# A two-layer diffusion block on eight cores: the last output projection in two passes, other segment tiles, the mixer's weights loaded in other pieces and at another place

## What was changed

The last segment's output projection runs in two passes: first the tile of 512 columns over all 8 blocks, then the two tiles of 256 over the blocks in reverse order, the very last piece split into two of 128 columns; three weight slots are used there, and five weight blocks are loaded again. The final norm of the first tile moves into the second pass. Segments of 1152 columns are cut into 512, 384, 256 in place of 512, 512, 128. The mixer's input matrix is kept in three pieces (k and v, u, q) with places of their own. On the last tile of a mixer all u blocks and pool blocks come first and the q projections last, and the loads of the output matrix are recorded between the two; the attention half of that matrix gets a place where the band table and the u blocks were.

```diff
-def subtiles(n, step=512):
+def subtiles(n):
     out, off = [], 0
-    while off < n:
-        m = min(step, n - off)
+    for m in {1280: (512, 512, 256), 1152: (512, 384, 256), 1024: (512, 512)}[n]:
...
+        wo_s += [at_x(2560, BF16, [NJ, 128])]
...
-        WIN = at_x(0, BF16, [8, 1280])
+        WINu, WINq, WINk = at_x(8192, BF16, [8, 512]), at_x(0, BF16, [8, 512]), at_x(16384, BF16, [8, 256])
...
-        WOUT = at_x(20480, BF16, [8, D])
+        WOUTp, WOUTa = at_x(20480, BF16, [4, D]), at_x(32768, BF16, [4, D])
...
+                def wo_load(d):
+                    slot = cnt["o"] % 3
...
-            return [lambda i=i: piece(i) for i in range(4)]
+            return [lambda w=w, c=c, i=i: piece(w, c, i) for (w, c) in ((WINk, 1024), (WINu, 0), (WINq, 512)) for i in range(2)]
...
+                if u_first:
+                    return steps + [vstep] + us + u_last + qs
...
-                    [lambda: cs_load(1536, 512)] + s3 + [wout_load],
+                    [lambda: cs_load(1536, 512)] + s3[:-4] + [wout_load] + s3[-4:],
...
+        def final_tail(c0, sts, wo_load, out_step):
+            (i0, o0, n0), (i1, o1, n1), (i2, o2, n2) = sts
+            m = n2 // 2
...
+            held = {}
+            for d in range(8):
+                held[d] = wo_load(d)
+                out_step(d, i0, o0, n0, held[d])
+                rows[0][d]()
+            side = products(0, o0, n0, 0, 3)
+            back = list(range(7, -1, -1))
+            for j, d in enumerate(back[:6]):
+                w = held[d] if j < 3 else wo_load(d)
+                out_step(d, i1, o1, n1, w)
+                if side:
+                    side.pop(0)()
+                out_step(d, i2, o2, n2, w)
+                for i in (1, 2, 3):
+                    rows[i][j]()
+            wa, wb = wo_load(1), wo_load(0)
+            for j, d, w in ((6, 1, wa), (7, 0, wb)):
+                out_step(d, i1, o1, n1, w)
+                rows[1][j]()
+            out_step(1, i2, o2, n2, wa)
+            rows[2][6]()
+            rows[3][6]()
+            out_step(0, i2, o2, m, wb)
+            rows[2][7]()
+            out_step(0, i2, o2 + m, m, wb, m)
+            rows[3][7]()
+            for i, o, n, x0 in ((1, o1, n1, 3), (2, o2, m, 7), (3, o2 + m, m, 11)):
+                for t in products(i, o, n, x0, 4):
+                    t()
```

More of the change, by code:

```diff
@@ L477, in build @@
         gate_l = [alloc(F32, [3, 8, 2]) for _ in range(2)]
-        epsb = alloc(F32, [2])
+        epsb = alloc(F32, [1])
         psc = alloc(F32, [4])
@@ L503, in build @@
         nset = [(acc, accb, rstd), (at_x(104704, F32, [512]), at_x(106752, BF16, [512]), at_x(107776, F32, [512])),
-                (at_x(0, F32, [512]), at_x(2048, BF16, [512]), at_x(3072, F32, [512]))]
-        stage = [at_x(8192 + 4096 * i, F32, [2, 512]) for i in range(3)] + [at_x(20480 + 2048 * i, F32, [2, 256]) for i in range(8)]
-        WIN = at_x(0, BF16, [8, 1280])
+                (at_x(0, F32, [128]), at_x(512, BF16, [128]), at_x(768, F32, [128])),
+                (at_x(1280, F32, [128]), at_x(1792, BF16, [128]), at_x(2048, F32, [128]))]
+        stage = ([at_x(8192 + 4096 * i, F32, [2, 512]) for i in range(3)] + [at_x(20480 + 2048 * i, F32, [2, 256]) for i in range(4)]
+                 + [at_x(28672 + 1024 * i, F32, [2, 128]) for i in range(8)])
+        WINu, WINq, WINk = at_x(8192, BF16, [8, 512]), at_x(0, BF16, [8, 512]), at_x(16384, BF16, [8, 256])
         WPR = at_x(8192, BF16, [4, D])
@@ L661, in mod_dots, with rstd_steps @@
             return tasks
-        def rstd_steps(c0, n, sq_eng="act", add_eng="dve", ns=0):
+        def rstd_steps(c0, n, sq_eng="act", add_eng="dve", ns=0, back=False):
             acc, accb, rstd = nset[ns]
             def step(k):
-                h = hT.at(k, slice(c0, c0 + n))
+                h = hT.at(7 - k if back else k, slice(c0, c0 + n))
                 a = acc.at(slice(0, n))
@@ L806, in in_steps, with ffn @@
             return load_to, [lambda j=j: step(j) for j in range(NJ)]
-        def ffn(l, f, i_norm, segs, extra=(), pre=(), last_seg_extra=(), skip_first_norm=False, tail_side=(), lead=0, last_tiles=None):
+        def ffn(l, f, i_norm, segs, extra=(), pre=(), last_seg_extra=(), skip_first_norm=False, tail_side=(), lead=0, last_tiles=None, tail=None):
             curp["par"] = l % 2
@@ L853, in ffn, with out_step @@
                 main = []
-                def out_step(d, ti, off, n, w):
+                def out_step(d, ti, off, n, w, lo=0):
                     bk = banks([4, 5, 0, 1, 2, 3])
                     b = bk.v(0, 0, n)
-                    g = gTt[ti].at(slice(None), slice(0, n))
+                    g = gTt[ti].at(slice(None), slice(lo, lo + n))
                     S.mm(lambda: [(b.ap, w.ap[:, j, :], g.ap[:, j, :], j == 0, j == NJ - 1) for j in range(NJ)],
@@ L861, in out_step @@
                     resid(bk, c0 + off, n, i_norm, d)
+                def wo_load(d):
+                    slot = cnt["o"] % 3
+                    cnt["o"] += 1
+                    w = wo_s[slot]
+                    S.dma("pool", "wo%d" % slot, w.ap, wo[l, f, d].rearrange("p (j c) -> p j c", j=NJ), writes=[w.at()], nbytes=1441792)
+                    return w
+                if tail and si == len(segs) - 1:
+                    tail(c0, sts, wo_load, out_step)
+                    continue
                 for d in range(8):
@@ L881, in win_load, with piece @@
         def win_load(l):
-            def piece(i):
-                w = WIN.at(slice(2 * i, 2 * i + 2))
-                S.dma("pool", "win%d" % i, w.ap, win[l, :, 2 * i:2 * i + 2, :], writes=[w], nbytes=1310720)
-            return [lambda i=i: piece(i) for i in range(4)]
+            def piece(w, c, i):
+                v = w.at(slice(4 * i, 4 * i + 4))
+                m = v.ap.shape[-1]
+                S.dma("pool", "win%d_%d" % (c, i), v.ap, win[l, :, 4 * i:4 * i + 4, c:c + m], writes=[v], nbytes=2048 * m)
+            return [lambda w=w, c=c, i=i: piece(w, c, i) for (w, c) in ((WINk, 1024), (WINu, 0), (WINq, 512)) for i in range(2)]
         def cs_load(c0, n):
@@ L900, in mix_head @@
             par, curp["par"] = curp["par"], l % 2
-            steps = win_load(l)[:1] + [lambda: cs_load(0, 512)] + win_load(l)[1:] + a_norm(0, 512, nT0)
+            steps = win_load(l)[:2] + [lambda: cs_load(0, 512)] + win_load(l)[2:] + a_norm(0, 512, nT0)
             curp["par"] = par
@@ L929, in rope, with a_steps, proj @@
                 S.op("pool", lambda e: e.tensor_tensor(o.ap, t0.ap, t1.ap, ALU.add), reads=[t0, t1], writes=[o], n=n)
-            def a_steps(c0, n, qn, ublocks, nT):
+            def a_steps(c0, n, qn, ublocks, nT, u_first=False):
                 b0 = c0 // 128
                 nk = nT.at(slice(None), slice(0, n))
-                def proj(col, m, o):
+                def proj(w, col, m, o):
                     b = gbank().v(0, 0, m)
-                    S.mm(lambda: [(b.ap, WIN.ap[:, k, col:col + 128], nT.ap[:, k, 0:m], k == 0, k == 7) for k in range(8)],
-                         reads=[WIN.at(slice(None), slice(col, col + 128)), nk], writes=[b], dur=8 * mmt(m))
+                    S.mm(lambda: [(b.ap, w.ap[:, k, col:col + 128], nT.ap[:, k, 0:m], k == 0, k == 7) for k in range(8)],
+                         reads=[w.at(slice(None), slice(col, col + 128)), nk], writes=[b], dur=8 * mmt(m))
                     rope(b, m, o)
@@ L950, in ustep @@
                     uslot[blk] = u
-                    S.mm(lambda: [(b.ap, nT.ap[:, k, j:j + 128], WIN.ap[:, k, 0:512], k == 0, k == 7) for k in range(8)],
-                         reads=[WIN.at(slice(None), slice(0, 512)), nk], writes=[b], dur=8 * mmt(512), order=[u.at()])
+                    S.mm(lambda: [(b.ap, nT.ap[:, k, j:j + 128], WINu.ap[:, k, :], k == 0, k == 7) for k in range(8)],
+                         reads=[WINu.at(), nk], writes=[b], dur=8 * mmt(512), order=[u.at()])
                     S.op("dve", lambda e: e.tensor_copy(u.ap, b.ap), reads=[b], writes=[u.at()], cost="psum")
@@ L959, in pairs @@
                     def pairs():
-                        return [(b.ap[:, 128 * j:128 * j + 128], nT.ap[:, k, 128 * j:128 * j + 128], WIN.ap[:, k, 1152:1280], k == 0, k == 7)
+                        return [(b.ap[:, 128 * j:128 * j + 128], nT.ap[:, k, 128 * j:128 * j + 128], WINk.ap[:, k, 128:256], k == 0, k == 7)
                                 for j in range(nb) for k in range(8)]
-                    S.mm(pairs, reads=[WIN.at(slice(None), slice(1152, 1280)), nk], writes=[b], dur=8 * nb * mmt(128))
+                    S.mm(pairs, reads=[WINk.at(slice(None), slice(128, 256)), nk], writes=[b], dur=8 * nb * mmt(128))
                     o = Vt.at(slice(b0, b0 + nb))
                     S.op("act", lambda e: e.copy(o.ap, b.ap.rearrange("p (b d) -> p b d", b=nb)), reads=[b], writes=[o], n=128 * nb)
-                steps = [lambda: proj(1024, n, kT.at(slice(c0, c0 + n)))]
```

(39 more changed lines are left out.)

## The computation

```python
def swiglu(n, w_in, w_out):
    a, b = jnp.split(n @ w_in, 2, axis=-1)
    return (jax.nn.silu(a) * b) @ w_out

for l in range(2):                       # D_MODEL 1024, D_FF 2816, SEQ 4096, context 256
    h = h + 0.5 * mx[:, 2] * swiglu(norm_modulate(h, norm_ffn1[l], ...), w_ffn1_in[l], w_ffn1_out[l])
    n = norm_modulate(h, norm_mix[l], ...)
    u, q, k, v = jnp.split(n @ w_in[l], [512, 1024, 1152], axis=-1)
    pool_out = pool_mixer(u, ...)        # centred means over 2, 4, 8, 16 tokens, then a small matrix
    attn_out = latent_attention(rope(q), rope(k), v, ...)   # window of 128 to each side, and the context
    h = h + mx[:, 5] * (jnp.concatenate([pool_out, attn_out], -1) @ w_out[l])
    h = h + 0.5 * mx[:, 8] * swiglu(norm_modulate(h, norm_ffn2[l], ...), w_ffn2_in[l], w_ffn2_out[l])
return rmsnorm(h, norm_final)
```

## Where the time went without the edit

| what | value |
|---|---|
| median of the runs | 2705.23 us |
| the profiled execution, its own time | 2706.05 us |
| its span in the profile | 2704.5 us (cores 2695.2 to 2704.5) |
| TensorE busy | 2588.3 us, 96% |
| VectorE, ScalarE, GpSimd busy | 46%, 34%, 13% |
| loads of `wo`: number, size, from issue to landing | 64, 704 KB, 6.4 us |
| loads of `wab`: number, size, from issue to landing | 176, 512 KB, 5.9 us |
| loads of `win`: number, size, from issue to landing | 8, 640 KB, 11.7 us |

### Profiler output for the unedited kernel

The page is one execution under the profiler, slowest core; times in us unless marked ns, Lnnn a source line. Parts: engine busy times, 40 slices in busy tenths (PEclk is TensorE's granted clock), DMA queues, the critical chain, the costliest instruction groups (busy, mean ns, idle before and its releaser), DMA issues.

```text
span 2704.5 us, 43139 instructions; the slowest of 8 cores (2695.2 to 2704.5 us)
## 1 busy us (share of the span) xinstructions
PE 2588.3 (96%) x15136; PEld 1361.9 (50%) x15410; DVE 1256.0 (46%) x2229; ACT 909.0 (34%) x1504; POOL 341.9 (13%) x502
## 2 busy tenths in 40 slices
PE   3999999999999899999999999999999999999997
PEld 1555555554433455555555555555544344445665
DVE  3583378126756588349443222322157562133324
ACT  4422222115767413221333112211047762123211
POOL 2110011003320021012000000000023200000000
PEclk9999999999999999999999999999999999999998
DMA  9784388440030488349532433254510314443734
GB/s 190 171 138 66 62 122 135 79 79 15 13 59 10 74 134 141 68 85 148 100 64 48 79 62 61 44 92 71 90 37 9 67 22 70 78 70 65 149 60 106
DMA packets 72843, 218.54 MB, mean 81 GB/s; under 512 B 8628, under 2 KB 11188, under 8 KB 72120
## 3 DMA queue, kind: packets, MB, share of 16 engines
q0 software_dynamic: 58464, 190.08, 42.4%
q1 hardware_dynamic: 14168, 25.69, 3.1%
HBM read 394.26 MB, written 8.39 MB: 149 GB/s over the span
## 4 chain that ended last, share of the span: by engine, by line
PE 92%; DVE 2%; issue 2%; ACT 2%; DMA 1%; POOL 0%; DVEq 0%; ACTq 0%; SPq 0%; POOLq 0%
PE ps L351 82%; PE ps L349 10%; DMA arena<-xT 1%; ACT arena L728 1%; DVE arena L725 1%; ACT arena L1050 0%; DMA arena<-wout 0%; DVE arena L681 0%; DVE arena L1180 0%; DMA arena<-cB 0%; DVE arena L705 0%; ACT arena L1078 0%; DVE arena L927 0%; POOL arena L929 0%; DVE arena L953 0%
## 5 line engine op out<-in xcount | busy, mean ns | idle before, releaser
L351 PE MATMUL ps<-arena 128*128 128x512 bf16 (+7 forms) x13270 | 2492.6, 335 | 79.9 <-DMA arena<-wmod 24.1
L351 PEld LDWEIGHTS ps<-arena 128*128 128x128 bf16 (+2 forms) x13519 | 1224.3, 98 | 1173.9 <-issue 173.0
L349 PE MATMUL ps<-arena 128*128 128x512 bf16 (+6 forms) x1866 | 625.2, 348 | 21.5 <-DVE arena L681 13.8
L787 DVE TENSOR_TENSOR arena<-arena,ps 128x512 bf16<-128x512 f32 (+2 forms) x506 | 294.3, 583 | 696.5 <-PE ps L349 640.2
L785 ACT ACTIVATE arena<-ps 128x512 f32<-128x512 f32 (+2 forms) x506 | 259.4, 513 | 1010.3 <-PE ps L349 886.1
L741 DVE SCALAR_TENSOR_TENSOR arena<-ps,arena 128x512 f32<-128x512 f32 (+3 forms) x296 | 176.5, 608 | 449.1 <-PE ps L349 447.8
L646 DVE SCALAR_TENSOR_TENSOR arena<-arena 128x1024 bf16<-128x1024 bf16 x256 | 309.0, 1221 | 38.7 <-DMA arena<-wmodT 19.3
L349 PEld LDWEIGHTS ps<-arena 128*128 128x128 bf16 (+2 forms) x1891 | 183.9, 99 | 153.7 <-issue 36.3
L359 POOL DMA_DIRECT2D arena<-wab x176 | 94.1, 538 | 1064.9 <-PE ps L349 1041.9
L676 ACT ACTIVATE arena<-arena 128x512 f32<-128x512 f32 (+2 forms) x240 | 128.4, 548 | 264.3 <-DVE arena L741 204.1
L728 ACT ACTIVATE arena<-arena 128x512 bf16<-128x512 f32 (+3 forms) x320 | 197.6, 680 | 49.4 <-DVE arena L725 44.8
(11 more groups left out here) (47 smaller groups left out, 366.9 us busy)
## 6 DMA issues: line engine op xcount, KB each, us to landing
arena<-wab POOLq DMA_DIRECT2D x176, 512.0 KB, 5.9
arena<-wo POOLq DMA_DIRECT2D x64, 704.0 KB, 6.4
arena<-wmodT POOLq DMA_DIRECT2D x128, 256.0 KB, 6.2
outT<-arena SPq DMA_DIRECT2D x24, 256.0 KB, 4.1
arena<-xT SPq DMA_DIRECT2D x2, 2560.0 KB, 21.6
arena<-win POOLq DMA_DIRECT2D x8, 640.0 KB, 11.7
arena<-wmod POOLq DMA_DIRECT2D x16, 256.0 KB, 21.6
arena<-cB SPq DMA_DIRECT2D x8, 512.0 KB, 3.5
```

The costliest lines, as they stand in the source:

```text
L349: self.ops["pe"].append(lambda e, o=o, l=l, r=r, st=st, sp=sp: e.matmul(o, l, r, start=st, stop=sp).then_inc(h, 1))
L351: self.ops["pe"].append(lambda e, o=o, l=l, r=r, st=st, sp=sp: e.matmul(o, l, r, start=st, stop=sp))
L787: S.op("dve", lambda e, b=bs[1], sa=sa, g=g: e.tensor_tensor(g.ap, sa.ap, b.ap, ALU.mult), reads=[sa, bs[1]], writes=[g], n=n, cost="psum")
```

## Timing with the edit

New time over old: 0.9979, so close to no change.

The changed kernel takes 0.9979 of the time of the kernel before, with a 95% interval of 0.997 to 0.9988: about 5.7 us less. In some executions of these kernels the cores of a die run at a lower clock, down to 0.81, or a pair of cores runs late by some 27 us, which widens the intervals of the experiments' ratios; so medians of the executions without either are given beside them, here 2697.45 us after and 2702.18 us before (4.7 us less). The profiled execution took 2697.87 us with a span of 2696.3 us.

A forecast was written before the change was run, and what follows sets the result against it. TensorE, 96% busy, was taken as the bound, so only its waits inside the mixers and behind the last output projection could pay. The terms 0 - 3 - 7.5 + 3 were summed to about -8 us, giving 2697 us, range 2686 to 2708.

The forecast's parts named there:

- The tiles of 1152 columns give nothing: Segments of 1152 columns: tiles of 128 already stream at the full rate, so 384 + 256 instead gains about 0.
- The mixers give 3 us: Two mixers: output-matrix loads started behind the pool blocks, four query projections as filler, remove TensorE's wait; 3 us gained.
- The tail gives 7.5 us behind TensorE's last product: Kernel's end: eight closing products move under TensorE, some 9 us of the 16.9 stay, so 7 to 8 us go.
- Five reloads in the second pass: Last output projection: slots come free one 4.9 us step before use, loads land after 6.4 us; charged 3 us.
- The starvation that the prediction named as the way to 2722 us: Second pass: three slots starve it, five reloads cost 6.4 us each, clock falls, late GpSimd rotations hold attention; near 2722 us.

## Review

### Why the prediction was right in sum and wrong in its terms

The main cause of the measured gain of 5.7 us is the mixers: with their part of the change alone the kernel fell by 6.9 us (2696.80 against 2703.69), with the two-pass tail alone it rose by 2.2 us.

- *The tiles of 1152 columns give nothing.* Right. The stretch that holds such a segment between two landmarks took 543.99 us in both kernels. A tile of 128 columns cost what its columns cost: its matmuls go at 56 ns a piece in the chain, and those of 512 columns at 216. The Trainium skill, page "TensorE: Matmul & The Clock Gate", section "Wait — 56ns, not 53.3ns?", gives 55.6 and 215.7 ns from start to start at these sizes at the full clock; the trace agrees.
- *The mixers give 3 us, since TensorE stood idle for the output matrix for only 1.6 us, with perhaps a little slow clock behind it.* The mechanism was right, the term was mis-sized: it measured 6.9 us. The step that failed is to price a late load by the idle time that bears its name. While the matrix was on its way, TensorE had only attention blocks to do, and these wait for ScalarE's exponentials; so most of the price stood under another name. In the first mixer between 755 and 870 us the waits for the exponentials fell from 4.3 to 1.2 us, on all eight cores, and the wait for the load, which stood on three cores only, from at most 1.6 to 0; in the second mixer, between 1980 and 2250 us, those for the exponentials fell from 6.8 to 3.7 us on the slowest core. Some of that came back as new waits, 1.3 us for the copies of the output matrix's half with the pool matrix folded in, in the first mixer: in all, TensorE's waits in the two stretches with a mixer fell by 2.0 and 3.0 us in the median of the cores, and the stretches themselves by 2.5 and 4.4. The other 2 us fit the clock, but were not measured apart: from 780 to 800 us TensorE was granted 0.83 to 0.91 on seven of the eight cores before and 1.00 on all after. The Trainium skill, page "TensorE: Matmul & The Clock Gate", section "What's actually happening", tells of two levels, 1.2 and 2.4 GHz, the higher one released by activity; the trace agrees in so far as the stretch with fewer waits is the one at 1.00. That the early start of these loads is the cause, and not the order of the projections or the pieces, was shown by holding only the loads back: the kernel rose to 2710.44 us, 7.0 above the kernel before. The order without early loads is thus a loss, of some 5 us (7.0 less the 2.2 that the tail costs; the loads then also start 6.8 us later than before, which is not told apart from it), and the early loads, which the order makes possible, bring about 12 to 13 (from 7.0 above to 4.7 or 5.7 below).
- *The tail gives 7.5 us behind TensorE's last product.* It gave 4.8: from that product to the end it was 16.9 us before and 12.0 after. The prediction took 9 for what stays; it left out that all 24 products of the three smaller pieces still come after it (the last 23 took 7.05 us on VectorE): the eight of 512 columns did move under TensorE, but the split into two pieces of 128 made eight new ones. The pieces of 128 columns were also run ahead of the last ones of 256, so that it was not a small piece that ended the projection.
- *Five reloads in the second pass, the one over the two tiles of 256, cost 3 us, since a slot comes free only one step of 4.9 us before its weights are wanted and a load takes 6.4 to land.* They cost 6.2: the last output projection took 82.96 us in place of 76.75. Of these, 4.3 us are waits of TensorE for the weights, and 1.7 a block of 21 matmuls at 4.12 us, at a granted clock of 0.58, where such a block takes 2.46 at 1.00. The step of 4.9 us held for the first three reloads, which were issued at 2644.63, 2649.65 and 2654.45 us, though the second of them took 10.7 us to land and cost 1.9 of the 4.3. It failed for the last two: round robin left a slot unused that was free at 2658.71 us, and gave them slots that came free later, so that the fourth was issued at 2666.11 us and cost the other 2.4. Taking the slots in the order in which they come free brought the whole kernel to 2693.27 us (2697.45 without that) and the stretch from the last output projection to the end from 94.9 to 91.0 us in the median of the cores. So the tail as a whole was +1.4 us in the profile, with the two terms of -7.5 and +3 measured as -4.8 and +6.2. The starvation that the prediction named as the way to 2722 us, 6.4 us for each of five reloads, did not come.

The sum of -8 us (its terms make -7.5) was near the measured -5.7 because the mixers gave 3.9 us more than forecast and the tail 6 to 7 less. That two errors of opposite sign nearly met is luck, and so is the forecast of 2697 us against 2697.45: it was counted from 2705.23 us, and the kernel before took 2702.18 beside the changed one. What stays open is how much of the remaining waits for weights in the second pass, with the slots in order (1.1 us on the slowest core, 0 to 3.9 on the others), is DMA bandwidth: there the reloads took 10.5 us to land, against 6.4 in the kernel before, beside 2 MB of output stores. Moving those stores was not tried.

### What to carry to other kernels

Price a late load by what the engine does while it waits, not by the idle time under the load's name: where an engine fills the gap with work that is bound elsewhere, the price stands in that work's waits and in the clock. An order that only makes room for an early load can cost time by itself, so take the two together or not at all. When a pass runs backwards over buffers that were filled forwards, hand out the buffers in the order in which they come free, or a reload waits for a buffer in use while another stands free; and read from the trace which reload that is, as a scheduler may turn their order round.

### What the runs showed of the hardware

With all eight cores busy with dense matmuls for 96% of the span, TensorE was granted a mean clock of 0.991 to 0.995 of full speed on every core in the profiled executions before and after, and 22 matmuls of 512 columns went at 216 ns each. Loads of 704 KB for the output projection landed in 6.4 us in the median of the kernel before; in its last stretch, beside four stores of 512 KB, they took 8.6 us in the changed kernel and 10.5 us with the slots taken as they come free.
